# An HGRN2 phase in two stages: the next block's projections interleaved with the current block's recurrence

## What was changed

The body of a block is cut into two generators. `g1` holds the projections, the gate operations, the masked product and the state updates of the chunks with their scaling; `g2` holds the recurrence, the sample states, the norm and the gated result. `run_interleaved` takes one step of `g1` of the next block and one of `g2` of the current block in turn, until both are done. The f projection comes ahead of the q projection. What `g2` reads has two buffers. To make room, `oT` holds two heads instead of four, and so the output projection runs after every second head with two terms; the sample states are loaded, worked on and stored in four groups of four sequences inside `g2`, each load being issued in the loop behind the store of the group before, where the load of all 16 used to be issued at the head's start.

```diff
+        def run_interleaved(gens):
+            alive = [g for g in gens if g is not None]
+            while alive:
+                for g in list(alive):
+                    try:
+                        next(g)
+                    except StopIteration:
+                        alive.remove(g)
...
-            oT = walloc([128, 4, NT], BF16)
+            oT = walloc([128, 2, NT], BF16)
...
-            t_qt = R([128, 512], BF16, 1)
+            t_qt = R([128, 512], BF16, 2)
...
-            S0r = R([128, 16, 128], F32, 1)
-            Sp16 = R([128, 16, 128], BF16, 1)
-            Vblk = R([128, 16, 128], BF16, 1)
+            S0g_r = R([128, 4, 128], F32, 2)
+            Sp4_r = R([128, 4, 128], BF16, 1)
+            Vb4_r = R([128, 4, 128], BF16, 2)
...
+            def g1(h, bi, hand):
...
+                for comp, bk in ((1, bf_), (0, bq), (3, bg)):
+                    for kc in range(KC):
+                        mm(pbank[bk][:, :nb], wv[:, kc, comp * 128:(comp + 1) * 128], xnT[:, kc, c0:c0 + nb],
+                           kc == 0, kc == KC - 1, [wb, xnT_b[bi]], [pb_b[bk]], signal=(kc == KC - 1))
+                        yield
...
+                act(f_t[:, :nb], pbank[bf_][:, :nb], AF.Sigmoid, [pb_b[bf_]], [f_b])
+                yield
...
+            def g2(h, bi, d):
...
+                if not is_s:
+                    for ci in range(nch):
+                        Sn_t, Sn_b = t_S.next()
+                        vstt(Sn_t[:], S_t[:], sc_t[:, 16 + ci:17 + ci], T_t[:, ci, :], ALU.mult, ALU.add,
+                             [S_b, sc_b, T_b], [Sn_b])
+                        yield
+                        Sp_t, Sp_b = t_Sp.next()
+                        amul(Sp_t[:], S_t[:], sc_t[:, 32 + ci:33 + ci], [S_b, sc_b], [Sp_b])
+                        yield
+                        mm(pbank[4][:, ci * 64:(ci + 1) * 64], Sp_t[:], qt_t[:, ci * 64:(ci + 1) * 64], False, True,
+                           [Sp_b, qt_b], [pb_b[4]], signal=True, sgc=True)
+                        yield
+                        S_t, S_b = Sn_t, Sn_b
+                    hs["S"] = (S_t, S_b)
+                else:
+                    P.dma("sync", Sp_o[h, :, :], S_t[:], reads=[S_b])
+                    for q in range(4):
+                        S0t, S0b = S0g_r.next()
+                        P.dma("sync", S0t[:], S0d[4 * q:4 * q + 4, h, :, :].rearrange("j d v -> d j v"), writes=[S0b])
...
+                        vtt(S0t[:], S0t[:], tq_t[:], ALU.add, [S0b, tq_b], [S0b])
+                        P.dma("sync", Ss_o[4 * q:4 * q + 4, h, :, :].rearrange("j d v -> d j v"), S0t[:], reads=[S0b])
+                        yield
...
+            for i, (h, bi) in enumerate(items):
+                d = hand["d"]
+                nxt_g1 = g1(items[i + 1][0], items[i + 1][1], hand) if i + 1 < len(items) else None
+                run_interleaved([nxt_g1, g2(h, bi, d)])
+                if bi == len(BLOCKS) - 1 and h % 2 == 1:
+                    out_proj(w_hout, (h // 2) * 256, 2, oT, oT_b)
```

## The program it belongs to

```python
def hgrn2_recurrence(q, k, v, log_f, S0):
    L = math.gcd(T, CHUNK)                  # 64 for the prompt, 8 for the sample tokens
    def step(S, inp):
        b = jnp.cumsum(fc, axis=2)
        decay = jnp.exp(jnp.where(causal[:, :, None], b[:, :, :, None, :] - b[:, :, None, :, :], -jnp.inf))
        A = jnp.einsum('bhtd,bhsd,bhtsd->bhts', qc, kc, decay)
        o = jnp.einsum('bhts,bhsv->bhtv', A, vc) + jnp.einsum('bhtd,bhdv->bhtv', qc * jnp.exp(b), S)
        bL = b[:, :, -1:, :]
        S_new = jnp.exp(bL[:, :, 0, :, None]) * S + jnp.einsum('bhsd,bhsv->bhdv', kc * jnp.exp(bL - b), vc)
        return S_new, o
...
def hgrn2_mixer(h, S0, w_in, lb, out_norm_w, w_out):
    q, f, i, g = jnp.split(h @ w_in, [hk, 2 * hk, 2 * hk + hv], axis=-1)
    forget = lb + (1.0 - lb) * jax.nn.sigmoid(f)
    log_f, k = jnp.log(forget), 1.0 - forget
    o, S_T = hgrn2_recurrence(silu(q), k, i, log_f, S0)     # per head of 128; S0 is 0 for the prompt
    o = head_rmsnorm(o, out_norm_w) * silu(g)
    return o @ w_out, S_T
```

## Baseline

| what | value |
|---|---|
| median of 3 runs | 3700.33 us (3698.71 to 3923.54) |
| profiled execution, its own time | 3698.91 us |
| its span, slowest core; all cores | 3697.3 us; 3673.1 to 3697.3 |
| busy over the span | PE 63%, DVE 41%, ACT 35%, POOL 2% |
| busy of 1300 us, from 100 to 1400 us | PE 619.5, DVE 542.0, ACT 585.9 |
| granted clock there, in stretches of 100 us | 0.60 to 0.67, but 0.77 and 0.88 in the two with an output projection |
| a head, from one store of the prompt state to the next (396.10, 537.78, 678.16) | 141.7 and 140.4 us |
| VectorE in an output projection, one addition of 128x512 | 0.69 us, then 0.28 to 0.38 us idle |
| VectorE in the sample block, one operation of 128x512 | 0.69 us |

### Profiler output for the unedited kernel

One profiled execution on the slowest core, in us unless ns is written; L12 is line 12 of the kernel. 1 busy time (PEld: TensorE's weight loads), 2 busy tenths in 40 slices (PEclk: granted clock), 3 DMA queues, 4 the chain that ended last, 5 costly groups with the idle time before them and its releaser, 6 DMA issues.

```text
span 3697.3 us, 41890 instructions; the slowest of 8 cores (3673.1 to 3697.3 us)
## 1 busy us (share of the span) xinstructions
PE 2325.7 (63%) x12282; PEld 1176.3 (32%) x12282; DVE 1515.4 (41%) x3190; ACT 1297.9 (35%) x2714; POOL 73.0 (2%) x90
## 2 busy tenths in 40 slices
PE   6344444644444477999984453655644537799997
PEld 4122222222222223444443221222322213344445
DVE  2343434534344353253442244435434445334435
ACT  3344454344544523424243121220221212333334
POOL 0000000000000000000000000000000000000000
PEclk9666666766666688999996575766766758899999
DMA  3201202202020004222100303001100010422202
GB/s 107 34 10 26 35 7 40 35 1 36 4 43 24 1 12 57 35 35 39 20 1 1 35 1 41 1 6 30 18 5 19 1 27 9 69 35 35 35 12 103
DMA packets 124225, 100.43 MB, mean 27 GB/s; under 512 B 46036, under 2 KB 105052, under 8 KB 124004
## 3 DMA queue, kind: packets, MB, share of 16 engines
q0 software_dynamic: 78304, 52.50, 10.9%
q1 hardware_dynamic: 45700, 45.26, 4.3%
HBM read 127.92 MB, written 22.32 MB: 41 GB/s over the span
## 4 chain that ended last, share of the span: by engine, by line
PE 48%; DVE 21%; ACT 15%; issue 9%; DMA 6%; DVEq 1%; ACTq 1%; SPq 0%; POOLq 0%
PE pb L272 48%; DVE work L291 11%; ACT work L281 8%; ACT L281 4%; DVE work L301 3%; DMA work<-C 3%; ACT work L285 2%; DVE work L295 2%; DVE work L314 1%; DVE work L297 1%; DVEq L97 1%; DVE xT L291 1%; DVE xnT L301 1%; DMA work<-xin 1%; DMA wsl<-w_up 1%
## 5 line engine op out<-in xcount | busy, mean ns | idle before, releaser
L272 PE MATMUL pb<-xnT,wsl 128*128 128x512 bf16 (+1 forms) x3840 | 812.4, 376 | 93.6 <-DMA wsl<-w_up 41.7
L272 PE MATMUL pb<-work 64*128 64x128 bf16 (+8 forms) x1656 | 270.1, 278 | 855.8 <-DVE work L291 510.2
L291 DVE TENSOR_TENSOR xT<-xT,pb 128x512 f32<-128x512 f32 (+1 forms) x800 | 484.0, 607 | 656.5 <-PE pb L272 635.8
L281 ACT ACTIVATE work<-pb 128x512 f32<-128x512 f32 (+3 forms) x786 | 345.9, 445 | 973.6 <-PE pb L272 790.1
L272 PE MATMUL pb<-work,wsl 128*128 128x512 bf16 (+1 forms) x3200 | 627.9, 350 | 18.2 <-DVE xT L291 12.7
L272 PEld LDWEIGHTS pb<-xnT,wsl 128*128 128x128 bf16 x3840 | 377.0, 106 | 544.3 <-issue 239.1
L272 PEld LDWEIGHTS pb<-work 128*128 128x128 bf16 (+2 forms) x1656 | 129.9, 114 | 994.4 <-issue 973.4
L281 ACT ACTIVATE work<-work 128x512 bf16<-128x512 f32 (+8 forms) x758 | 357.5, 472 | 179.0 <-DVE work L295 61.9
L291 DVE TENSOR_TENSOR work<-work 128x2 f32<-128x2 f32 (+12 forms) x623 | 258.2, 420 | 354.7 <-ACT work L281 326.5
L272 PEld LDWEIGHTS pb<-work,wsl 128*128 128x128 bf16 x3200 | 281.8, 98 | 362.5 <-issue 90.6
L281 ACT ACT_TABLE_LOAD x171 | 219.4, 1283 | 377.9 <-PE pb L272 317.9
(11 more groups left out here) (55 smaller groups left out, 985.7 us busy)
## 6 DMA issues: line engine op xcount, KB each, us to landing
wsl<-w_up POOLq DMA_DIRECT2D x16, 1024.0 KB, 10.8
wsl<-w_dn POOLq DMA_DIRECT2D x16, 1024.0 KB, 9.5
work<-xin SPq DMA_DIRECT2D x17, 512.0 KB, 3.4
y<-work SPq DMA_DIRECT2D x17, 512.0 KB, 2.7
wsl<-w_hin POOLq DMA_DIRECT2D x32, 256.0 KB, 4.6
S_s<-work SPq DMA_DIRECT2D x8, 1024.0 KB, 5.6
wsl<-w_min POOLq DMA_DIRECT2D x8, 512.0 KB, 7.6
work<-C SPq DMA_DIRECT2D x8, 512.0 KB, 19.2
```

The lines of the kernel that those rows point to most:

```text
L272: return P.emit("tensor", lambda e: e.matmul(out, lhsT=lhsT, rhs=rhs, start=start, stop=stop, skip_group_check=sgc), reads, writes, signal)
L281: return P.emit("scalar", lambda e: e.activation(out=out, in_=in_, func=func, scale=scale, **kw), reads, writes)
L291: return P.emit(eng, lambda e: e.tensor_tensor(out=out, in0=in0, in1=in1, op=op), reads, writes)
```

## Measured

The edit cost 4.2% of the run time.

The changed kernel took 3854.3 to 3860.8 us, against 3698.7 to 3716.4 us of the kernel before: a ratio of 1.0416 (95% interval 1.0389 to 1.0443), about 155 us more, and outside the predicted range (3745 to 3845).

The account below looks back on a forecast made before the run. No engine was taken as full: a block's dependent steps follow each other, a full block every 30 us. 3700 - 31 (full blocks) + 92 (sample states) + 42 (output projection) = 3803 us; predicted 3800, range 3745 to 3845.

Parts of the forecast that it names:

- The step on the sample states: Sample block: quarter loads queued behind stores expose 3.5 us each, 10.5 a head; smaller operations about 1 us; together +92 us.
- The step on the output projection: Output projection, four times with two terms: VectorE's additions set 0.8 us a piece, 29 us a time, +42 us.
- The step on the full blocks: Full blocks, HGRN phase: recurrence hides under the next block's projections, gate chain does not; 14.2 us become 12.8, -31 us.
- the pacing: Interleaved recurrence in the HGRN phase: it goes at the pace of the projections between its matmuls; 14.2 us put at 12.8.
- The feared way to the other side: HGRN phase: denser matmuls bring 2.4 GHz earlier, full blocks 26 us (-96); quarter loads expose 1.5 us; 3690 us, no chance given.
- The other half of that case: Sample block: quarter loads expose only 1.5 us each, +44 us instead of +92; no separate chance given.

## Review

### Why the direction was right and the time too low

**The main cause is the loads of the sample states, queued behind stores.** The changed kernel works on a head's 16 sample states in four groups and issues the load of a group after the store of the one before, on one queue. VectorE then waited 24 times for a load, 106.6 us in all. With all four loads issued ahead, into four buffers instead of two, and nothing else altered, the changed kernel took 3735 to 3738 us instead of 3854 to 3861: 121 of the 155 us are gone. In the kernel before, the groups with their chained loads alone cost 130 us (3830 to 3834 us against 3702), 101 us of it such waits.

**The four parts:**

| part | predicted us | measured us |
|---|---|---|
| sample states in groups, loads chained | +92 | +130 |
| output projection four times instead of twice | +42 | +63 |
| f projection ahead of q | not priced | -71 |
| interleaving itself | -31 | +40 |
| sum | +103 | +162, the whole change +155 |

The first, second and third were measured as single edits of the kernel before, the last by taking the interleaving out of the changed kernel. The first and third are good to about 9 us each and the second stands on one run, so the 7 us between the sum and the whole are within the noise.

**Which steps failed.** The sum came out 52 us below the measured +155. Two terms were too small: the sample states by 38 us and the output projection by 21 us. A third was wrong in its mechanism: the interleaving, booked as a gain of 31 us, cost 40. That error of 71 us did not show in the sum, because a line that had no term, the f projection ahead of q, gained 71 us. That the two cancel is luck.

**The step on the sample states was right in mechanism and short in size.** It put 10.5 us of waiting in each head and 1 us for the smaller operations. The waits were 13.3 us a head. Where no weights of the output projection landed beside it, a group's load cost 3.6 to 4.4 us of idle VectorE, where 3.5 was put: the issue of the store, the issue of the load and 3.1 us to landing come one behind the other. In three of the heads weights of the output projection and of a coming head landed at the same time; the second group's load then cost 7.3, 7.8 and 9.4 us, and in the worst case it took 8.7 us to land. And the grouping itself cost 3 us a head instead of 1.

**The step on the output projection had the right pace and was 8 us short in its own term.** VectorE's additions did set the pace at 0.80 us each, and a projection added 32 us to its head where 29 was put; before it was 39 where 37 was put. That is +50 us instead of +42. The other 13 us of the 63 lie outside it and were not settled.

**The step on the full blocks gave nearly the right number for a wrong reason.** The argument was that the recurrence hides under the next block's projections, so that 14.2 us, from the scaled state updates to the sigmoid's table load, become 12.8. (24 blocks times 1.4 us are 34 us, not the 31 that were booked.) They became 12.4 us (558.97 to 571.34), but without interleaving they took 11.9 (666.04 to 677.91). The gain came from a line that the prediction passed over: f is projected first. In the kernel before, the sigmoid's table load waited 2.67 us for the f matmuls, which stood behind those of q; that one exchange alone made the kernel 71 us faster (3634 to 3635 us against 3699 to 3712), a full block falling from 29.8 to 27.7 us. With it, what stands ahead of the sigmoid is the recurrence and the norm, and hardly anything of the projections: 0.35 us of waiting for f in the block without interleaving. So there was almost nothing left for the interleaving to hide.

**Why interleaving cost 40 us.** The prediction named the pacing and then still booked a gain. In a full block three projection matmuls stood between two matmuls of the recurrence, and a chunk of 64 tokens took 0.68 us, at the higher clock, instead of 0.5; the norm's square began 10.25 us after the block's first masked product instead of 8.5. A faster norm and the saved wait for f gave 1.3 us of that back, so a full block was 0.5 to 0.7 us longer, 11 us in all. The gate chain behind it (13.2 us from the sigmoid's table load to the masked product) is the same with and without, and TensorE only idled longer in it: 14.52 us instead of 8.0. The larger part, 22 us, lies in the sample blocks, where VectorE waited 1.87 us for TensorE in the first group and 1.03 us in each of the next two instead of 0.24. The state matmul of a group stands behind three projections there: it began 1.35 us after the group's first small matmul (619.66 to 621.01), and 0.60 us after it without interleaving (752.83 to 753.43). The Trainium skill says, in "TensorE: Matmul & The Clock Gate", section "The mechanism", that matmuls start and end strictly in the order of the program. The trace agrees: that state matmul began only behind the three projections issued ahead of it (from 619.77 on), at 621.01, and ended after them (621.64 and 621.21).

**The feared way to the other side did not come.** It was that an earlier rise of the clock brings full blocks to 26 us. The clock did rise earlier: to 2.4 GHz at about 562 us, 5.6 us after the block's first masked product, and without interleaving about 14 us after it (677.4). But a full block still took 28.2 us, for the 13.2 us of its gate chain run on ScalarE and VectorE. The other half of that case, loads that expose little, is what issuing them ahead gave, and it was not in the change.

The Trainium skill's "DMA: Bandwidth & Descriptors", section "Rules for kernel authors", advises to issue a DMA early and wait for it late. These runs agree: the loads landed in 4.2 us (median) when issued ahead, longer than the 3.1 us of the chained ones, and cost nothing.

### What to carry to other kernels

When a tile is cut up to save memory, look where the loads of the pieces stand in their queue: a load written behind the store of the piece before costs its whole round trip each time, and all loads ahead of the loop gave 121 us back. Count also what a wait does to the other engines: 13 of these 121 us came from TensorE, which ran the groups at 2.4 instead of 1.2 GHz once VectorE no longer stood still between them. Before interleaving two stages, that is, issuing them in turns, ask which operand the long dependent chain waits for first and produce that first; here exchanging two projections gave 71 us, and the interleaving lost 40. Steps taken in turn hide only what the shorter list reaches; the chain that stands behind the longer list's matmuls stays exposed.

### What was not expected of the hardware

A 256 KB load in the Sync queue landed in 2.7 us at best and in 8.7 us, the longest, while a 512 KB and a 256 KB load of weights from the GpSimd queue were under way. The DMA issues in a stretch of the changed kernel around it (the times are the median of each row's landings that the trace holds):

```profile
S_s<-work SPq DMA_DIRECT2D x2, 256.0 KB, 2.8
work<-S SPq DMA_DIRECT2D x2, 256.0 KB, 8.7
wsl<-w_hout POOLq DMA_DIRECT2D x1, 512.0 KB, 8.6
wsl<-w_hin POOLq DMA_DIRECT2D x1, 256.0 KB, 7.1
```

The loads of the weights were slowed alike (7.1 us for 256 KB, median 4.6 over the run).

TensorE's clock moved with VectorE's waits for DMA. In the changed kernel TensorE stood still for 4.4 to 10.8 us ahead of each of the last three groups of a sample block, and the granted clock was 0.50 in their matmuls; with the loads issued ahead these gaps were 0.6 to 1.5 us and the clock was 1.00 in the second and third group, in all heads but the last. The same three projection matmuls took 1.44 us in the first case and 0.81 us in the other.
